# Gathering the tokens of the next experts inside the gate/up run, and a filler matmul before every attention head

## The edit

The quarter `2 * of_four` of the gather moves into the middle of the gate/up run, between its k = 3 and k = 4. Both quarters of a duo now use PSUM bank 1, where banks 1 and 3 held one each; so the second quarter waits until ScalarE has copied the first, the wait in the middle of the down projection goes, and the next selection waits for the second quarter's copy by VectorE. The scatter of the duo before stands right behind gate/up, in front of the transposes. In the first duo, which has no scatter, the second quarter stands ahead of the transposes instead of behind them. ScalarE copies the first quarter ahead of the silu instead of behind it. In attention the filler matmul runs ahead of the scores of all 16 jobs instead of the first three.

```diff
--- before.py
+++ after.py
@@ -188,7 +188,7 @@
             four = d // 2 + 1
             out += [(("gu", pass_, d), 0), (("hT", pass_, d), 0)]
             if four < FOURS:
-                out += [(("xg", pass_, four, d % 2 * 2 + f), 1 + 2 * f) for f in range(2)]
+                out += [(("xg", pass_, four, f), 1) for f in (d % 2 * 2, d % 2 * 2 + 1)]
             out += [(("yg", pass_, d, half), 2 + half) for half in range(2)]
             if d < DUOS - 1:
                 out += [(("pT", pass_, d + 1), 1)]
@@ -1417,13 +1417,14 @@
                 if len(ops) == 1:
                     q, k = ops[0]
                     acc = claim2(("S", j, 0), l)
-                    if j < 3:
-                        keep_running(acc, 1)
+                    keep_running(acc, 1)
                     nc.tensor.matmul(acc[:, 0:P], q[:, 0:P], k[:, 0:P], start=True, stop=True)
                     fill(nc.tensor.matmul(acc[:, P:TRI], q[:, P:SEQ], k, start=True, stop=True), ("S", j, 0))
                     return
                 for part, which in enumerate(((0, 1), (2,))):
                     acc = claim2(("S", j, part), l)
+                    if part == 0:
+                        keep_running(acc, 1)
                     for n, c in enumerate(which):
                         q, k = ops[c]
                         mm = nc.tensor.matmul(acc[:, n * SEQ:(n + 1) * SEQ], q[:, P:SEQ], k, start=True, stop=True)
@@ -1630,6 +1631,9 @@
                         for k in range(KT):
                             if d == 0 and k % 2 == 0:
                                 evicted(0, k // 2)
+                            if k == KT // 2 and four + 1 < FOURS:
+                                pe.wait_ge(pT_in.sem, pT_in.at(lp, d + 1))
+                                gather(four + 1, 2 * of_four)
                             for i in range(2):
                                 at = (2 * of_four + i) * SLOTS
                                 mm = nc.tensor.matmul(
@@ -1652,8 +1656,6 @@
                             pe.wait_ge(*expert_landed("down", d, i, l, pass_))
                         pe.wait_ge(hT_in.sem, hT_in.at(lp, d + 1))
                         for half in range(2):
-                            if half == 1 and d // 2 + 1 < FOURS:
-                                evicted(d // 2 + 1, 2 * (d % 2) + 1)
                             for j in range(2):
                                 for i in range(2):
                                     mm = nc.tensor.matmul(
@@ -1694,12 +1696,14 @@
                             wait_apart(pe, npass_done.sem, npass_done.at(l, 1))
                             passes = pe.value_load(npass[0:1, 0:1], min_val=1, max_val=PASSES)
                         gate_up2(d)
-                        if four + 1 < FOURS:
-                            pe.wait_ge(pT_in.sem, pT_in.at(lp, d + 1))
-                            gather(four + 1, 2 * of_four)
-                            if d > 0:
-                                scatter(d - 1)
+                        if d == 0:
+                            evicted(1, 0)
+                            gather(1, 1)
+                            turn_hidden(0)
+                        elif four + 1 < FOURS:
+                            scatter(d - 1)
                             turn_hidden(d)
+                            evicted(four + 1, 2 * of_four)
                             gather(four + 1, 2 * of_four + 1)
                         else:
                             scatter(d - 1, 0, 2)
@@ -1708,7 +1712,7 @@
                         down2(d)
                         if d < DUOS - 1:
                             if four + 1 < FOURS:
-                                evicted(four + 1, 2 * of_four)
+                                evicted(four + 1, 2 * of_four + 1)
                             else:
                                 pe.wait_ge(pT_in.sem, pT_in.at(lp, d + 1))
                             turn_picks(d + 1)
@@ -2029,12 +2033,12 @@
                         if pass_ == 0 and d == DUOS // 2:
                             wait_apart(act, npass_done.sem, npass_done.at(l, 1))
                             passes = act.value_load(npass[0:1, 0:1], min_val=1, max_val=PASSES)
+                        if four + 1 < FOURS:
+                            gathered(four + 1, 2 * of_four)
                         acc = content_p("gu", d)
                         if d >= 2:
                             act.wait_ge(h2_done.sem, h2_done.at(lp, d - 1))
                         nc.scalar.activation(sg[:, d % 2, :], acc[:, 0:EH], ACT.Silu).then_inc(g2_silu.sem, 1)
-                        if four + 1 < FOURS:
-                            gathered(four + 1, 2 * of_four)
                         acc = content_p("hT", d)
                         nc.scalar.activation(hT[:, d % 2, :], acc[:, 0:2 * P], ACT.Copy).then_inc(hT_in.sem, 1)
                         for half in range(2):
```

## The program it belongs to

```python
def hybrid_mixer(x, tabs, w_in, q_norm, kv_norm, w_uq, w_ukv, w_o):
    u = jnp.einsum('bsd,dc->bsc', x, w_in)
    ...
    o_a = mla_mixer(...)      # 8 heads: scores, softmax, values
    o_b = dsa_mixer(...)      # 4 heads on the 64 best keys of each query
    o_c = dilated_mixer(...)  # 4 heads x 3 windows, merged by their log-sum-exp
    return jnp.einsum('bsc,cd->bsd', jnp.concatenate([o_a, o_b, o_c], -1), w_o)

def hier_moe(x, rg_w, rg_b, re_w, re_b, w_gate, w_up, w_down):
    ...  # gate: for each token the weights of 2 experts of its best group
    for g in range(N_GROUPS):
        h = jax.nn.silu(jnp.einsum('td,edf->tef', t, w_gate[g])) * jnp.einsum('td,edf->tef', t, w_up[g])
        y = y + jnp.einsum('tef,efd->td', h * gate[:, g, :, None], w_down[g])

def second_block(x, ...):
    for l in range(DEPTH):
        x = layer_norm(ALPHA * x + hybrid_mixer(x, ...), ln1_g[l], ln1_b[l])
        x = layer_norm(ALPHA * x + hier_moe(x, ...), ln2_g[l], ln2_b[l])
```

## Baseline

| what | value |
|---|---|
| time, median of 3 runs | 1745.96 us (1745.40 to 1746.01) |
| profiled execution | 1745.96 us, span 1743.6 us, mean granted clock 0.995 |
| TensorE busy (PE) | 1714.8 us, 98% |
| VectorE busy (DVE) | 866.7 us, 50% |
| ScalarE busy (ACT) | 657.6 us, 38% |
| 1060 to 1160 us (expert loop, third layer of four) | PE busy throughout, granted clock 1.00, 401 to 422 GB/s |
| 975 to 990 us (attention jobs, third layer of four) | PE busy throughout, granted clock 1.00 |
| ScalarE's copy of the turned hidden values (L2039) | 0.38 us each |

### Its profile

One profiled execution on the slowest core, in us unless ns is written; L12 is line 12 of the kernel. 1 busy time (PEld: TensorE's weight loads), 2 busy tenths in 40 slices (PEclk: granted clock), 3 DMA queues, 4 the chain that ended last, 5 costly groups with the idle time before them and its releaser, 6 DMA issues. The chain is left out here.

```text
span 1743.6 us, 24273 instructions
## 1 busy us (share of the span) xinstructions
PE 1714.8 (98%) x9858; PEld 1307.6 (75%) x9858; DVE 866.7 (50%) x1403; ACT 657.6 (38%) x925; POOL 134.4 (8%) x194
## 2 busy tenths in 40 slices
PE   9999999999999999999999999999989999999997
PEld 6888889998888888999899875455449987545542
DVE  6565564444657565444558554322145965432213
ACT  4456353333454545333444522112134452212211
POOL 1020001111102001111111000000001100000000
PEclk9999999999999999999999999999999999999999
DMA  8544545553643544555366057999956515899993
GB/s 306 182 139 144 188 148 192 192 179 114 239 165 128 183 165 163 188 192 190 119 209 194 28 221 321 412 402 421 416 202 218 176 49 191 349 411 401 421 408 135
DMA packets 151678, 396.67 MB, mean 227 GB/s; under 512 B 19984, under 2 KB 84496, under 8 KB 126992
## 3 DMA queue, kind: packets, MB, share of 16 engines
q1 hardware_dynamic: 151568, 395.18, 61.4%
HBM read 394.10 MB, written 1.05 MB: 227 GB/s over the span
## 5 line engine op out<-in xcount | busy, mean ns | idle before, releaser
L815 PE MATMUL ps<-split,split 128*128 128x256 f32 (+3 forms) x1872 | 631.3, 337 | 1.8 <-DVE split L808 0.7
L819 PE MATMUL ps<-split,split 128*128 128x256 f32 (+3 forms) x1872 | 627.8, 335 | 0.1
L816 PE MATMUL ps<-split,split 128*128 128x256 f32 (+3 forms) x1872 | 623.9, 333 | 0.0
L793 DVE TENSOR_TENSOR split<-ring,split 128x2048 fp32r<-128x2048 f32 x137 | 314.6, 2304 | 256.3 <-ACT split L786 256.3
L815 PEld LDWEIGHTS ps<-split,split 128*128 128x128 f32 x1872 | 351.8, 188 | 36.8 <-issue 1.8
L819 PEld LDWEIGHTS ps<-split,split 128*128 128x128 f32 x1872 | 352.0, 188 | 35.6 <-DVE split L2109 0.7
L816 PEld LDWEIGHTS ps<-split,split 128*128 128x128 f32 x1872 | 353.2, 189 | 33.4 <-issue 0.5
L786 ACT ACTIVATE split<-ring 128x2048 fp32r<-128x2048 f32 x137 | 262.1, 1915 | 280.3 <-PE ps L819 272.8
L2703 DVE SCALAR_TENSOR_TENSOR arena<-arena,ps 128x256 f32<-128x256 f32 x32 | 15.4, 481 | 176.3 <-ACT arena L2035 176.3
L2035 ACT ACTIVATE arena<-ps 128x256 f32<-128x256 f32 x32 | 12.3, 384 | 226.4 <-PE ps L1635 226.4
L808 DVE TENSOR_TENSOR split<-ring,split 128x1536 fp32r<-128x1536 f32 (+3 forms) x44 | 80.7, 1851 | 28.2 <-ACT split L802 28.0
(11 more groups left out here) (262 smaller groups left out, 1993.9 us busy)
## 6 DMA issues: line engine op xcount, KB each, us to landing
ring<-in_w_in SPq DMA_DIRECT2D x52, 1024.0 KB, 4.9
ring<-in_w_gate_up SPq DMA_DIRECT2D x44, 1024.0 KB, 5.3
ring<-in_expert_w_gate SPq DMA_DIRECT2D x32, 1024.0 KB, 8.7
ring<-in_expert_w_up SPq DMA_DIRECT2D x32, 1024.0 KB, 11.1
ring<-in_expert_w_down SPq DMA_DIRECT2D x32, 1024.0 KB, 10.6
ring<-in_w_down SPq DMA_DIRECT2D x22, 1024.0 KB, 4.8
ring<-in_w_in SPq DMA_DIRECT2D x28, 768.0 KB, 4.5
high<-in_expert_w_gate SPq DMA_DIRECT2D x16, 1024.0 KB, 7.3
```

Of the source, the lines that this page charges most:

```text
L793: nc.vector.tensor_tensor(split(slot), slot, split(high[:, n % HIGH, :]), ALU.subtract).then_inc(low_done.sem, 1)
L815: nc.tensor.matmul(acc, sh, mh, start=start, stop=False)
L816: nc.tensor.matmul(acc, *second, start=False, stop=False)
L819: return nc.tensor.matmul(acc, *third, start=False, stop=stop)
```

## On the chip

The kernel now needs 0.81% more time.

The changed kernel takes 1759.44 us (1757.10 to 1760.42), the kernel before 1745.68 us: a ratio of 1.0081, 95% interval 1.0063 to 1.0098, so 11 to 17 us slower.

A forecast was written before the change was run, and what follows sets the result against it. TensorE was taken to set the pace, with hardly any waits; 9.5 us for switches, 1 us for first duos and 4.7 us for fillers make 15 us, less 1 us for overlap: 1760 us, range 1750 to 1765 us.

The forecast's parts named there:

- What bounds the stretch: Expert loop: TensorE's matmuls follow each other without a wait, busy for 98% of the span, so added work is paid in full.
- The switches: Gate/up runs: each gather put inside adds one entry and one departure, 0.34 us, 28 times: 9.5 us.
- The first duo of a layer: Experts: it loses the gather that covered ScalarE's copy of 0.38 us; 0.5 us twice, 1 us.
- The fillers: Attention: 26 more filler matmuls at 0.22 us, 5.7 us, of which perhaps 1 us falls into waits: 4.7 us.
- 1 us off for overlap: Whole change: 1 us taken off the sum of 15 us for what may overlap.
- The strongest way to the other side: Split runs hide the switch, fillers fall into waits, freed banks tighten the expert loop: 1741 us; chance of faster 0.13.
- No gain from the clock: Attention: the clock is already granted in full, so the added fillers buy nothing there.

The follow-up runs named there:

- the split undone: Changed kernel without its added fillers and with the first gather back behind the gate/up run, shared bank and moved waits kept: 1745.12 us, ratio 1.0002.
- the split alone: Kernel before with only the first gather of each duo moved into the middle of the gate/up run: 1754.76 us, ratio 1.0063.
- a second split: Changed kernel with the gather inside the gate/up run cut into two halves, one a step of k earlier: 1769.92 us, ratio 1.0150.

## Review

### Why the prediction was right, and which terms were off

The forecast was 1760 us, by some 14 us of work added to an engine that waits for nothing; measured were 1759.44 us against 1745.68 us. The main cause is TensorE's switch between the gate/up matmuls (64 columns of weights, two side by side, float32) and the gather's (128 columns, fp32r), which the change adds by putting a gather into the middle of each gate/up run; the two kinds differ in width and in number format, and what share each has was not separated (last section). It made the two expert stages 11.1 us longer; 13 more filler matmuls in each layer's attention gave 4.2 us. Cutting that gather into two pieces, one more switch there and back with the same matmuls, took another 4.7 us in each layer, 0.34 us for each of 14 duos. With the gather moved into the run and nothing else changed the kernel took 1754.76 us, against 1743.42 us for the kernel before on that chip. With the shared bank and the moved waits, but the gather behind the run as before, it took 1745.12 us, which can't be told from the kernel before by its time; its expert stages were 0.8 us longer each, in the first duo.

- *What bounds the stretch: right.* The forecast said that TensorE's matmuls follow each other without a wait, so that added work is paid in full. The period of a full duo grew from 15.50 to 15.86 us while no group of waits appeared in it. There was no stall that an earlier gather could have filled.
- *The switches, one entry and one departure in each of 28 duos at 0.34 us, 9.5 us: right.* The price was read from distances between starts at edges that the kernel had before, and a switch at a new place cost nearly the same: a full duo grew by 0.36 us. As the timeline of the changed kernel shows, the second departure goes to the scatter instead of the gather, and its price is alike: 0.53 us to the scatter's start where pairs follow at 0.43 us, and 1.96 us for the scatter instead of 1.85 us. The Trainium skill, page "TensorEngine Tiling (Array Packing)", section Key Properties, says that a change of the tiling mode drains TensorE; the gap of about 0.1 us at each edge, 0.09 and 0.10 us in this trace, agrees with it.
- *The first duo of a layer, 0.5 us on top of its switch, as ScalarE's copy of the turned hidden values is no longer covered: right in size, and right in cause.* It grew from 13.93 to 14.75 us, by 0.82 us, of which 0.34 us is the switch by the price above. The row of the list of waits that shows it in the changed kernel is

```profile
PE ps L1661 <- ACT arena L2043: 1.1, 2, 0.6
```

  which says that the down projection (L1661) waited 1.1 us in two waits, one in each layer, for that copy. Before, a gather stood between the transposes and the down projection.
- *The fillers, 26 times 0.22 us less 1 us for waits, 4.7 us: a little too much.* They cost 1.96 and 2.25 us in the two layers, 4.2 us or 0.16 us each. In place a filler takes 0.21 us. Ahead of scores with 96 rows it also spares them 0.06 us of a slow start that they paid without it; the forecast had no such term. In waits there was less to fill than the 1 us taken off: the list of waits lost one wait of 0.31 us in each layer. With the fillers alone the kernel took 1748.23 us against 1743.42 us.
- *1 us off for overlap: wrong.* Nothing overlapped among the switches; the expert stages grew by 11.1 us where 9.5 + 1 us were summed. That was 0.6 us too little and the fillers were 0.5 us too much, so without this term the sum of 15.2 us is what the stages gave, 15.3 us. That the medians lie 13.8 us apart, near the forecast with the term, doesn't speak for it: the interval is 11 to 17 us, and the clock in the router stage can move a single execution by 3 us (last section). To that extent the close hit is luck.
- *The strongest way to the other side, fillers that fall into waits and freed banks that tighten the loop, did not happen.* Of the listed waits only one of 0.31 us in each layer's attention was filled, and the expert loop had none to fill. The shared bank and the moved waits, without the gather inside the run, left the full duos at 15.5 us.
- *No gain from the clock: right for these stretches.* It was granted in full through the attention jobs both before and after (1.00 in both layers), so a filler there had nothing to win.

### What to carry to other kernels

Where an engine is busy throughout, as TensorE here, look for a cost in the distances between starts; the list of waits did not show this one. Measure what the first instruction behind a change of shape costs, and count how many such changes a new order has. Keep matmuls of one tile shape and one number format together, and put work that must move at an edge that exists already. Where the granted clock is full without it and the engine does not wait, a filler matmul is plain extra work: 0.16 us each here.

### What the runs showed beside that

The clock can fall in the router stage, between 1035 and 1043 us of layer 3 or at the same place of layer 4, in some executions and not in others. Ahead of that stretch TensorE ran 12 fillers, 16 transposes and the 32 router matmuls of 36 columns; in it stand 14 more fillers. The windows of the kernel before, and then of the changed one; the columns are the length, the busy us of PE, PEld, DVE, ACT and POOL (with counts of instructions), the granted clock, the DMA share and GB/s:

```profile
1035.00:1043.00 8.00, 8.00 (x31) 4.41 (x31) 4.42 (x21) 0.27 (x1) 0.00 (x0) 0.57 1.01 423
```

```profile
1035.00:1043.00 8.00, 7.88 (x55) 5.49 (x54) 6.06 (x25) 1.43 (x3) 0.00 (x0) 1.00 1.01 421
```

A mean of 0.57 means that 2.4 GHz gave way to 1.2 GHz for most of the stretch, and the stage took 18.26 us instead of 15.36 us, 2.9 us. With the split undone it fell in layer 4 instead (0.50 from 1472 to 1478 us), with the split alone in neither, with the fillers alone in layer 3 for some 4 us, and with a second split in both (0.72 from 1036 to 1042 us, 0.57 from 1488 to 1492 us). So these traces show no link to the change; in the profiled execution before it cost 2.9 us, about a fifth of the effect that was measured, and comparing stages instead of spans keeps it out.

What part of a switch belongs to the width of the tile and what to the number format was not separated by a run. Rows of the kernel before give a hint (the profile prints fp32r as f32):

```profile
1570.13 2.01 PE L1673 MATMUL ps<-split 128*128 128x512 f32 x8
1571.98 0.39 PE L1646 MATMUL ps<-ident,arena 128*128 128x128 f32 x2
1572.12 0.36 PE L1596 MATMUL ps<-split 128*128 128x256 f32 x1
1572.33 0.29 PE L1596 MATMUL ps<-split,split 128*128 128x256 f32 x1
...
1575.89 0.59 PE L1659 MATMUL ps<-arena 128*64 128x512 f32 x1
...
1576.32 0.59 PE L1659 MATMUL ps<-arena 128*64 128x512 f32 x1
1576.85 0.44 PE L1608 MATMUL ps<-ident,split 128*128 128x128 f32 x2
```

Behind two transposes of full width in float32 (L1646) the gather starts after 0.14 us, without a gap that could be seen, and its first matmul still takes 0.21 us instead of 0.12 us. Behind the down projection (L1659, 64 columns) the next transposes (L1608, 128 columns), both in float32, start after 0.53 us, where pairs follow at 0.43 us. So the gap of 0.10 us appears where the width alone changes, and the slow first gather matmul also where the width does not. How the 0.14 us of the way back divide stays open.
